# Right-hand sums by accumulating DMA, left sums from merged rows, merge chunks of 512 and 576

### What is the reference?

```python
u_a = (o_a * silu(z_a)) @ w_pa                      # 512 rows
u_b = (o_b * silu(z_b)) @ w_pb                      # 1,024 rows
merged = sigmoid(g_a) * u_a + sigmoid(g_b) * u_b    # 2,048 rows
y = rmsnorm(x + gate * (merged @ w_out), g_final)   # w_out is 2,048 x 2,048
```

### Which lines change?

Sixteen blocks `V` of sums of `w_out` are built in scratch memory: during 16 steps of the input projection the sync engine's queue copies one block of 1 MB, and one step later GpSimd's queue adds a second block onto it with an accumulating DMA. In the output projection all 56 right blocks then come as plain loads into a ring of four buffers. The left sums are taken on GpSimd straight from the ring of merged rows, after every second merge step, and stored in scratch. Blocks of the contraction are now the even and odd groups of 128 rows; signs of some additions at the end of the products change with the sums. The merge chunks go from 384 and 704 columns to 512 and 576, the later one in two pieces of 288. The loads of `o` and `z` are split by group, and buffers move.

```diff
+        V_BLOCKS = 16
+        V_STEPS_AT = [*range(20, 35, 3), *range(PAIRS + 3, PAIRS + 36, 3)]
+        assert len(V_STEPS_AT) == V_BLOCKS and V_STEPS_AT[-1] < STEPS - 1
+
+        def w_block(h, g, name):
+
+            rows = ins["w_out"][0][h * (D // 2):(h + 1) * (D // 2)].rearrange("(j two p) n -> two j p n", two=2, p=P)
+            c0 = g * (D // 2) + (name[1] == "2") * 4 * P
+            return rows[int(name[0]) - 1][:, :, c0:c0 + 4 * P]
...
+        V_HOMES = [scr["merged"][0:4, :, 5 * P - SMP:9 * P - SMP], scr["merged"][4:8, :, 5 * P - SMP:9 * P - SMP],
+                   *flat_blocks(scr["proj"][0:2], 0, 1), *flat_blocks(scr["pages"], 0, 2), *flat_blocks(scr["resid"], 64 * D, 8),
+                   *flat_blocks(scr["score"], 0, 3)]
+        V_ORDER = [(h, g, name) for h in range(2) for g in range(2) for name in ("V1", "V3", "V2", "V4")]
+        v_block = lambda h, g, name: V_HOMES[V_ORDER.index((h, g, name))]
+        V_PARTS = []
+        for h, g, name in V_ORDER:
+            start, more = {"V1": ("11", "12"), "V3": ("22", "12"), "V2": ("22", "V1"), "V4": ("21", "V2")}[name]
+            V_PARTS.append([v_block(h, g, x) if x[0] == "V" else w_block(h, g, x) for x in (name, start, more)])
...
-        COLS = ((0, 3 * P), (3 * P, TOK))
-        PIECES = (((0, 3 * P),), ((0, 3 * P), (3 * P, 5 * P + SMP)))
+        COLS = ((0, 4 * P), (4 * P, TOK))
+        PIECES = (((0, 4 * P),), ((0, 2 * P + SMP // 2), (2 * P + SMP // 2, 4 * P + SMP)))
...
+        m_out = [at(f"m_out{i}", [P, WN[1]], F32, A0 + off) for i, off in enumerate((169472, 171776, 190464, 192768))]
+        sums = [at(f"sums{i}", [P, 4, 2 * P], F32, A0 + off) for i, off in enumerate((46080, 129536))]
...
         of_unit = lambda s: (s // 4, s // 2 % 2, s % 2)
-        X_AT = lambda i: A0 + 4096 * i
-        Z_AT = lambda i: A0 + 70144 + 4096 * i
-        w11 = at("w11", [P, 4, NW], F32, X_AT(0))
-        w12 = at("w12", [P, 4, NW], F32, X_AT(2))
-        w22 = at("w22", [P, 4, NW], F32, X_AT(4))
-        w21 = at("w21", [P, 4, NW], F32, Z_AT(12))
...
+        SLOTS = 4
+        w_raw_at = [at(f"w_ring{i}", [P, 4, NW], F32, A0 + 8192 * i) for i in range(SLOTS)]
...
-        sums = at("sums", [P, 2, 2, PAIR], F32, Z_AT(28))
...
         SUM_OF = ("S3", "S1", "S4", "S2")
+        SUM_TILES = {(0, 0): T_QA + KT, (0, 1): T_QB, (1, 0): T_QB + 4, (1, 1): T_QB + 8}
+        RIGHT = ("V1", "11", "21", "V2", "V3", "22", "V4")
         LEFT = ("S1", "A11", "A12", "S2", "S3", "S4", "A22")
...
+        m_rows = scr["proj"][T_QA:T_QA + KT]
...
-        def load_w(sp, s, name):
-
-            x = [n for n, _ in W_TILES].index(name)
...
+        def load_w(sp, w):
+            s, n = w // 7, w % 7
             _, h, g = of_unit(s)
-            sp.dma_start(W_TILES[x][1][:], w_block(h, g, name)).then_inc(w_in_landed[x], 16)
-
...
+            src = v_block(h, g, RIGHT[n]) if RIGHT[n][0] == "V" else w_block(h, g, RIGHT[n])
+            sp.dma_start(w_raw_at[w % SLOTS][:], src.rearrange("j p n -> p j n")).then_inc(w_in_landed[w % SLOTS], 16)
...
 
             def take_sums(x):
-                q, h = SUM_TURN[x // 4]
-                a11, a21, a12, a22 = (sums[:, k, t] for k in range(2) for t in range(2))
-                pool.wait_ge(sums_landed, SUMS_LANDED0 + 32 * (x + 1))
-                for y, (out, one, two, op) in enumerate(((a11, a11, a21, ALU.subtract), (a21, a21, a22, ALU.add),
-                                                         (a22, a22, a11, ALU.subtract), (a12, a12, a22, ALU.subtract))):
-                    need(pool, sums_set, 4 * x + y, SUMS_SET0)
-                    nc.gpsimd.tensor_tensor(out, one, two, op).then_inc(sums_set, 1)
+                q, h, j = x // 8, x // 4 % 2, x % 4
+                left, right = m_out[2 * x % 4], m_out[(2 * x + 1) % 4]
+                a11, a21, a12, a22 = (tile[:, t * PAIR:(t + 1) * PAIR] for tile in (left, right) for t in range(2))
+                s3, s1, s4, s2 = (sums[x % 2][:, y] for y in range(4))
+                if x >= 2:
+                    pool.wait_ge(sums_stored[x % 2], SUMS_STORED0 + 16 * (x // 2))
+                nc.gpsimd.tensor_tensor(s1, a21, a22, ALU.subtract).then_inc(sums_set, 1)
+                nc.gpsimd.tensor_tensor(s3, a11, a21, ALU.subtract).then_inc(sums_set, 1)
+                pool.wait_ge(sums_set, SUMS_SET0 + 4 * x + 1)
+                nc.gpsimd.tensor_tensor(s2, s1, a11, ALU.subtract).then_inc(sums_set, 1)
+                pool.wait_ge(sums_set, SUMS_SET0 + 4 * x + 3)
+                nc.gpsimd.tensor_tensor(s4, a12, s2, ALU.add).then_inc(sums_set, 1)
                 pool.wait_ge(sums_set, SUMS_SET0 + 4 * x + 4)
-                j = x % 4
-                pool.dma_start(sum_rows[q, h][:, :, j * PAIR:(j + 1) * PAIR].rearrange("b p n -> p b n"),
-                               sums[:].rearrange("p k t n -> p (k t) n")).then_inc(sums_stored, 16)
-
-            def weight_sum(s, x):
-                if x == 0:
-                    w_landed_for(pool, s, "11")
-                    w_landed_for(pool, s, "12")
-                    nc.gpsimd.tensor_tensor(w12[:], w12[:], w11[:], ALU.subtract).then_inc(w_sum, 1)
-                if x == 1:
-                    w_landed_for(pool, s, "22")
-                    pool.wait_ge(u_lo_set, U_LO_SET0 + STEP_N + 7 * s + 1)
-                    nc.gpsimd.tensor_tensor(w12[:], w22[:], w12[:], ALU.subtract).then_inc(w_sum, 1)
-                if x == 2:
-                    pool.wait_ge(u_lo_set, U_LO_SET0 + STEP_N + 7 * s + 2)
-                    pool.wait_ge(w_sum, W_SUM0 + 4 * s + 2)
-                    nc.gpsimd.tensor_tensor(w11[:], w12[:], w11[:], ALU.subtract).then_inc(w_sum, 1)
-                if x == 3:
-                    w_landed_for(pool, s, "21")
-                    pool.wait_ge(u_lo_set, U_LO_SET0 + STEP_N + 7 * s + 3)
-                    nc.gpsimd.tensor_tensor(w21[:], w21[:], w12[:], ALU.subtract).then_inc(w_sum, 1)
+                first = SUM_TILES[q, h]
+                pool.dma_start(scr["proj"][first:first + 4, :, j * PAIR:(j + 1) * PAIR].rearrange("b p n -> p b n"), sums[x % 2][:])\
+                    .then_inc(sums_stored[x % 2], 16)
...
                 store_merged(n)
-                if 7 <= n < 10:
-                    gated_o(1, n - 7)
-                if n == 24:
-                    pool.wait_ge(gate_moved, GATE_MOVED0 + 32)
-                if n >= 24:
-                    load_sums(n - 24)
-                if n == 29:
-                    weight_sum(0, 0)
-                if n >= 24:
-                    take_sums(n - 24)
-            x = STEP_N - 24
+                if n == 1:
+                    pool.wait_ge(os_out, NB)
+                if n % 2:
+                    take_sums(n // 2)
+                if 8 <= n < 11:
+                    gated_o(1, n - 8)
             for s in range(UNITS):
                 q, h, g = of_unit(s)
                 for place in range(4):
-                    if x < 16:
-                        load_sums(x)
-                    if place < 3:
-                        weight_sum(s, place + 1)
-                    elif s < UNITS - 1:
-                        weight_sum(s + 1, 0)
-                    if x < 16:
-                        take_sums(x)
-                        x += 1
                     if place == 0 and s > 1 and of_unit(s - 1)[1]:
                         gated(s - 1, "21", "a6")
...
 
-        def w_source(s, n):
-
-            return (w12, w11, w21, w12, w11, w22, w21)[n]
-
         def w_high(act, w):
-            s, n = w // 7, w % 7
-            if n in (0, 3, 4, 6):
-                act.wait_ge(w_sum, W_SUM0 + 4 * s + {0: 1, 3: 2, 4: 3, 6: 4}[n])
-            else:
-                w_landed_for(act, s, {1: "11", 2: "21", 5: "22"}[n])
+            act.wait_ge(w_in_landed[w % SLOTS], W_IN0[w % SLOTS] + 16 * (w // SLOTS + 1))
             if w < 2:
                 act.wait_ge(prod_done, PROD_DONE0 + steps_done(STEP_N - 2 + w))
             else:
                 act.wait_ge(p2_done, P2_DONE0 + w - 1)
-            nc.scalar.copy(wide(u_hi[w % 2]), w_source(s, n)[:]).then_inc(u_hi_set, 1)
+            nc.scalar.copy(wide(u_hi[w % 2]), w_raw_at[w % SLOTS][:]).then_inc(u_hi_set, 1)
 
         def w_low(dve, w):
             dve.wait_ge(u_hi_set, U_HI_SET0 + STEP_N + w + 1)
-            nc.vector.tensor_tensor(wide(u_lo[w % 2]), w_source(w // 7, w % 7)[:], wide(u_hi[w % 2]), ALU.subtract)\
+            nc.vector.tensor_tensor(wide(u_lo[w % 2]), w_raw_at[w % SLOTS][:], wide(u_hi[w % 2]), ALU.subtract)\
                 .then_inc(u_lo_set, 1)
 
-        LEFT_ORDER = [(0, n) for n in (1, 2, 0, 3, 4, 5, 6)] + [(k, n) for k in range(1, 4) for n in range(7)]
-        left_no = lambda k, n: LEFT_ORDER.index((k, n)) + 1
...
+
+        def copy_right(sp, b):
+
+            dst, src, _ = V_PARTS[b]
+            if b == 0:
+                sp.wait_ge(prep_stored, 32 * len(PREP_STEPS))
+            if b == 3:
+                sp.wait_ge(idx_pages, 32)
+            if b == 5:
```

(187 more changed lines are left out.)

66 lines of the change are left out of this document (21 added, 45 removed).

### What did one profiled run look like?

One profiled execution on the slowest core, in us unless ns is written; L12 is line 12 of the kernel. 1 busy time (PEld: TensorE's weight loads), 2 busy tenths in 40 slices (PEclk: granted clock), 3 DMA queues, 4 the chain that ended last, 5 costly groups with the idle time before them and its releaser, 6 DMA issues. The chain is left out here.

```text
span 3116.5 us, 56182 instructions
## 1 busy us (share of the span) xinstructions
PE 2866.6 (92%) x21443; PEld 2678.8 (86%) x21443; DVE 2007.2 (64%) x2850; ACT 1088.0 (35%) x1795; POOL 1400.5 (45%) x1233
## 2 busy tenths in 40 slices
PE   5979999999999999999999998999998997668995
PEld 4849999999999999999999997888688996556774
DVE  4587887777776767767775324765456444359777
ACT  5233222332223422333443336644333111234433
POOL 3165566633333455445444433322413024777456
PEclk8999999999999999999999999999998998789997
DMA  9943544445453677778987667634997575445554
GB/s 346 361 132 128 176 157 154 160 153 170 134 159 131 214 165 189 179 170 208 236 228 199 173 180 227 184 114 125 291 317 224 179 227 210 142 145 155 149 172 115
DMA packets 420540, 582.57 MB, mean 187 GB/s; under 512 B 38397, under 2 KB 312509, under 8 KB 418895
## 3 DMA queue, kind: packets, MB, share of 16 engines
q1 hardware_dynamic: 380376, 442.66, 45.1%
q0 software_dynamic: 32800, 112.37, 15.5%
q10 hardware_dynamic: 7200, 25.53, 2.2%
HBM read 413.21 MB, written 168.83 MB: 187 GB/s over the span
## 5 line engine op out<-in xcount | busy, mean ns | idle before, releaser
L3528 PE MATMUL banks<-h_hi,wc_lo 128*128 128x272 f32 x4256 | 1227.9, 289 | 0.0
L3528 PEld LDWEIGHTS banks<-h_hi,wc_lo 128*128 128x128 f32 x4256 | 801.8, 188 | 0.0
L3526 PE MATMUL banks<-h_hi 128*128 128x272 f32 x2432 | 703.8, 289 | 11.9 <-DVE col L3328 9.1
L3527 PE MATMUL banks<-h_lo,h_hi 128*128 128x272 f32 x2432 | 701.9, 289 | 0.0
L3526 PE MATMUL banks<-h_hi,wc_hi 128*128 128x272 f32 x1824 | 526.5, 289 | 1.2 <-DVE mod_t L3399 0.8
L3527 PE MATMUL banks<-h_lo,wc_hi 128*128 128x272 f32 x1824 | 526.3, 289 | 0.0
L3526 PEld LDWEIGHTS banks<-h_hi 128*128 128x128 f32 x2432 | 459.5, 189 | 14.0 <-DVE wc_lo L3311 7.3
L3527 PEld LDWEIGHTS banks<-h_lo,h_hi 128*128 128x128 f32 x2432 | 460.8, 189 | 0.0
L3164 ACT COPY col<-banks 128x544 f32<-128x544 f32 x304 | 186.7, 614 | 652.3 <-PE banks L3528 624.1
L3311 DVE TENSOR_TENSOR wc_lo<-xn_t,h_hi 128x512 fp32r<-128x512 f32 x228 | 188.4, 853 | 279.1 <-ACT h_hi L3141 279.0
L3526 PEld LDWEIGHTS banks<-h_hi,wc_hi 128*128 128x128 f32 x1824 | 343.3, 188 | 4.9 <-issue 4.1
(11 more groups left out here) (360 smaller groups left out, 5799.7 us busy)
## 6 DMA issues: line engine op xcount, KB each, us to landing
raw<-in_w_in SPq DMA_DIRECT2D x76, 1024.0 KB, 6.7
scratch_proj<-col SPq DMA_DIRECT2D x78, 544.0 KB, 3.2
ada_w<-in_w_ada SPq DMA_DIRECT2D x16, 2048.0 KB, 14.0
w<-in_w_out SPq DMA_DIRECT2D x32, 1024.0 KB, 5.6
col<-scratch_proj POOLq DMA_DIRECT2D x44, 544.0 KB, 6.5
scratch_proj<-col ACTq DMA_DIRECT2D x42, 544.0 KB, 4.0
scratch_proj<-col POOLq DMA_DIRECT2D x32, 544.0 KB, 5.8
gate_w<-in_w_ada SPq DMA_DIRECT2D x16, 1024.0 KB, 5.8
```

What stands on the lines that cost most here:

```text
L3526: nc.tensor.matmul(dst, hi[:, j, :], high, start=(fresh and j == 0), stop=False, skip_group_check=True)
L3527: nc.tensor.matmul(dst, hi[:, j, :], low, start=False, stop=False, skip_group_check=True)
L3528: mm = nc.tensor.matmul(dst, lo[:, j, :], high, start=False, stop=(j == KB - 1), skip_group_check=True)
```

### How long did it take before?

| what | before |
|---|---|
| median time of three runs | 3117.72 us (3106.92 to 3120.93) |
| the profiled execution's own time | 3117.99 us |
| its span | 3116.5 us |
| granted clock of TensorE, mean | 0.966 |
| TensorE (PE) busy | 2866.6 us (92%) |
| VectorE (DVE) busy | 2007.2 us (64%) |
| GpSimd (POOL) busy | 1400.5 us (45%) |
| ScalarE (ACT) busy | 1088.0 us (35%) |
| memory read, written | 413.21 MB, 168.83 MB |

### Did it help?

Slower: a run takes 1.1% more time than it did.

| | before | after |
|---|---|---|
| median time (four runs each) | 3116.18 us | 3149.44 us (3145.92 to 3155.49) |
| ratio, 95% interval | | 1.0112 (1.0084 to 1.0141) |
| the profiled execution's span | 3116.5 us | 3149.1 us |
| granted clock of TensorE, mean | 0.966 | 0.960 |
| GpSimd (POOL) busy | 1400.5 us | 1229.5 us |

The change made the kernel 33 us slower. The stages after the input projection, in the windows view, first of the kernel after and then of the kernel before, in the columns of the earlier trace rows: attention, merge, output projection, tail.

A forecast was written before the change was run, and what follows sets the result against it. The prediction held that TensorE did not bound the output projection, which waited for sums in one GpSimd queue. Its terms: 3117.7 - 104 (output projection) - 3 (merge) + 6 (input projection) = 3017 us, range 2990 to 3056.

The forecast's parts named there:

- The output projection: Stage from 2606 to 3082 us: taking both kinds of sum out of it saves, with the last stretch, 104 us together.
- The merge: Merge stage before the output projection: columns kept, three pieces per row block; no change, perhaps 3 us less at its start.
- The input projection: Gets 16 copies and 16 accumulating DMAs of 1 MB, which mostly fit; 6 us allowed for delayed loads and halves.
- The other side: Input projection: accumulating DMAs ahead of halves in GpSimd's queue stall TensorE 128 us, ending at 3140; slower by over 0.5%: 0.03.

### Why was the prediction wrong?

The measured time was 3149 us against a forecast of 3017, and 33 us over the kernel before; the main cause is one term of the sum, the cost of building the right sums during the input projection. It was put at 6 us and measured 158 (3149.4 against 2991.6 us with the building left out).

- **The output projection: right.** The forecast was that with both kinds of sum off GpSimd's queue the stage would run near TensorE's rate, 104 us less. It fell from 473 to 362 us, 111 less. TensorE's wait for the low part of the weights went from 79.8 to 6.3 us, and the stage's granted clock from 0.89 to 0.98. With the weight sums alone taken out of the kernel before, 88 us went.
- **The merge: right in sign, too small.** Forecast 3 us less, measured 20 (306 to 286). TensorE stood idle for 14 us of it before and not at all after, and the granted clock went from 0.97 to 1.00.
- **The input projection: the step that failed.** The forecast allowed 6 us, because TensorE was "busy 711.02 of 720 us late in it with a DMA share of 0.77, so they mostly fit". A mean share of the engines says how much room there is over a stage, not how long a small load waits behind a burst. VectorE works in order, and the rows that it rotates are loaded one block ahead; the first of three loads for a block landed in 2.9 us (median) and 4.2 at most, and VectorE waited 1.3 us for them in all. Beside the new transfers the median was still 3.0 us, but the longest 13.8, and 18.8 for the other two. VectorE's wait became 175.6 us, and TensorE waited 114.2 us for VectorE to empty its banks, 15.5 for gate weights and 5.9 for ScalarE. After such a pause it ran below full clock: from 1200 to 1300 us at a mean of 0.87, a busy matmul took 82.71 / 599 = 0.138 us in place of 100.00 / 798 = 0.125. In sum the projection's end came 162 us later, 128 of them idle and 34 by the slower matmuls.
- **Two parts made it.** The 16 copies alone cost 68 us. The 16 accumulating DMAs, with the copies moved to early steps, cost 95 us, and that came from the eight which read `w_out`: with a block of scratch as their source, and the same bytes, the kernel took 2995.5 us in place of 3087.1. In the trace such an addition is 2,064 packets and lands in about 30 us; one from scratch is 272 packets and lands in about 10. The forecast costed both as "1 MB". Whether it is the packets' number or size, or the strided place they are read from, was not separated. The Trainium skill, "DMA: Bandwidth & Descriptors", section "Why small descriptors are slow (HBM only)", has a fixed cost of about 3 cycles for each packet beside one cycle for every 32 bytes. For 512 bytes that gives an estimate of 19 cycles for 16, too little by itself for a landing three times as long as measured here.
- **The two parts delay the rows in different ways.** With the copies alone, VectorE had eight waits of over 2 us (86.5 us in all), and for all eight the first load's issue on the sync queue, behind a copy and a load of raw weights, had taken 5.0 to 9.4 us in place of 0.32. With only the additions beside the rotation, no such issue took over 0.58 us, but in the four longest waits the last of the three loads landed 15.0 to 18.8 us after its issue. In the changed kernel both kinds are there, eight waits each, 103.0 and 59.1 us.
- **The place counts as much as the amount.** With the same copies and additions in steps 3 to 33, before any row is rotated, the kernel took 3016.9 us: 25 us for the building, 100 us faster than before the change. No small load for VectorE's rotation stands there, and the engines have more room too (a share of 0.47 from 330 to 1000 us against 0.76 from 1100 to 1850, with nothing built); the two were not separated.
- **The other side was named, with nearly the right time, in part by luck.** The forecast gave as the strongest way to a slower kernel that accumulating DMAs stall the projection's own additions of halves, 128 us, to end at 3140 us, at a chance of 0.03. The building cost 158 us, 30 more, and the later stages gained about 23 more than forecast (130 against 107), so the two misses nearly cancel in the 3140; the chance was far too low. The path was for the most part not the one named: GpSimd's additions of halves did land later, in 8.4 us (median, 26.2 at most) in place of 6.5 (11.4), and ScalarE waited 36.0 us for them, but TensorE waited only 5.9 us for ScalarE. Nor did they hold up the rows to be rotated, which come by the sync queue: from 1100 us on the sync engine waited 61.0 us for such additions before it loaded rows, against 88.7 in the kernel before.

What stays open is why the third load comes so much later than the first beside an addition from `w_out`, and how much of the copies' 68 us the slow issue makes by itself, since the last load then also landed 7.1 to 10.3 us after its own issue, against a median of 3.5. The Trainium skill, "DMA: Bandwidth & Descriptors", section "Issuing engines are not separate DMA queues", says that DMAs of all issuing engines run on the same 16 engines and interleave. The run with the copies moved away agrees: its additions stood in GpSimd's queue, and VectorE waited 101.5 us for loads of the sync queue.

### What carries over to other kernels?

Before background transfers are put into a stage bound by TensorE, look for the small just-in-time load there that an in-order engine waits for, and ask how long the burst in front of it lasts; the mean DMA share does not tell it. Price an accumulating DMA by its landing time and its packets in a trace, and not by its bytes alone: with the same bytes, eight of them with another source made 91.5 us. If there is an earlier stretch without such loads and with a lower DMA share, the same work may cost a sixth there (25 against 158 us).

### What did the runs show of the hardware?

- An accumulating DMA of 1 MB from memory to memory was 272 packets of about 3.9 KB and landed in 8.6 to 12.1 us with both sides contiguous (the run in which all 16 read scratch); with a source of rows of 2 KB it was 2,064 packets of about 0.5 KB, a quarter of a row each, and landed in 28.3 to 31.6 us in the changed kernel. The plain copies from such rows were (401384 - 393128) / 16 = 516 packets each, about one for each of the 512 rows.
- GpSimd needed 1.9 to 2.2 us to issue an addition from `w_out` and 0.9 to 1.2 for one from scratch.
- With 16 additions of 1 MB from scratch beside a projection already at a DMA share near 0.8, and the copies early, the time rose by 4 us only (7 by the ratios to the kernel before), from 2991.62 us (2988.26 to 2993.03) to 2995.53 (2993.16 to 3005.77).
- Behind a 1 MB copy from memory to memory and a 1 MB load of raw weights on the sync queue, the issue of a 272 KB load took 5.0 to 9.4 us in eight cases, and 0.32 us at the median of all 52.
- TensorE stood idle from about 1276 to 1285 us in the changed kernel; its granted clock was 0.50 from 1282 to 1290 us and 1.00 again from 1292 us on.
